# Seven plain pairs in the first two FFNs, and the sums of a part's first two pairs made in the down projection before it

**Profile.** The page is one execution under the profiler, slowest core; times in us unless marked ns, Lnnn a source line. Parts: engine busy times, 40 slices in busy tenths (PEclk is TensorE's granted clock), DMA queues, the critical chain, the costliest instruction groups (busy, mean ns, idle before and its releaser), DMA issues.

```text
span 2870.3 us, 42000 instructions
## 1 busy us (share of the span) xinstructions
PE 2782.4 (97%) x16287; PEld 2423.6 (84%) x16287; DVE 1728.1 (60%) x2519; ACT 1492.5 (52%) x2387; POOL 1640.6 (57%) x930
## 2 busy tenths in 40 slices
PE   9999999999999999999999999789999999999998
PEld 7877777898998787789898978678989878889897
DVE  6767528485665593848485646746727556376372
ACT  6546536464545683646363544635526446455362
POOL 5435557565657577656565758526646542375554
PEclk9999999999999999999999999999999999999999
DMA  4211222233233222223223333022233322132332
GB/s 148 81 61 58 70 78 97 96 102 103 96 99 98 72 92 92 88 88 104 98 94 103 96 88 110 8 67 95 93 106 107 91 90 74 60 101 85 110 99 86
DMA packets 88934, 257.32 MB, mean 90 GB/s; under 512 B 17441, under 2 KB 22689, under 8 KB 88737
## 3 DMA queue, kind: packets, MB, share of 16 engines
q1 hardware_dynamic: 77600, 252.14, 27.3%
q10 hardware_dynamic: 11136, 2.49, 0.5%
HBM read 248.30 MB, written 2.10 MB: 87 GB/s over the span
## 4 chain that ended last, share of the span: by engine, by line
PE 70%; DVE 16%; ACT 4%; issue 4%; POOL 3%; DMA 1%; DVEq 0%; SPq 0%; ACTq 0%; POOLq 0%
PE bank L452 9%; PE bank L454 9%; PE bank L453 9%; PE bank L1570 8%; PE bank L1571 8%; PE bank L1572 8%; DVE bank L1941 2%; POOL wlo L3537 1%; PE bank L484 1%; PE bank L489 1%; PE bank L485 1%; DVE bank L2002 1%; DVE bank L1999 1%; DVE w_sy L1952 1%; PE bank L1007 1%
## 5 line engine op out<-in xcount | busy, mean ns | idle before, releaser
L3537 POOL TENSOR_TENSOR wlo<-raw,whi 128x1024 fp32r<-128x1024 f32 (+3 forms) x214 | 471.4, 2211 | 527.6 <-ACT whi L397 520.0
L397 ACT ACTIVATE whi<-raw 128x1024 fp32r<-128x1024 f32 (+3 forms) x494 | 459.1, 933 | 480.6 <-DMA raw<-in_f_dn 188.7
L452 PE MATMUL bank<-h_hi,whi 128*128 128x512 f32 x864 | 341.5, 395 | 2.2 <-ACT xbc L1216 2.2
L1840 POOL TENSOR_TENSOR wlo<-raw,whi 128x1024 fp32r<-128x1024 f32 (+1 forms) x112 | 258.5, 2324 | 138.1 <-ACT whi L397 138.1
L454 PE MATMUL bank<-h_hi,wlo 128*128 128x512 f32 x864 | 336.4, 389 | 0.0
L453 PE MATMUL bank<-h_lo,whi 128*128 128x512 f32 x864 | 336.3, 389 | 0.0
L1850 POOL TENSOR_TENSOR wlo<-raw,whi 128x1024 fp32r<-128x1024 f32 x84 | 202.5, 2410 | 146.4 <-DVE w_sy L1952 68.3
L452 PE MATMUL bank<-w_act_hi,whi 128*128 128x512 f32 x648 | 252.8, 390 | 1.7 <-POOL wlo L1840 1.3
L454 PE MATMUL bank<-w_act_hi,wlo 128*128 128x512 f32 x648 | 252.2, 389 | 0.0
L453 PE MATMUL bank<-w_act_lo,whi 128*128 128x512 f32 x648 | 252.1, 389 | 0.0
L1855 POOL TENSOR_TENSOR wlo<-raw,whi 128x512 fp32r<-128x512 f32 x84 | 109.0, 1298 | 192.5 <-DVE bank L1941 192.5
(11 more groups left out here) (589 smaller groups left out, 7965.1 us busy)
## 6 DMA issues: line engine op xcount, KB each, us to landing
raw<-in_f_up SPq DMA_DIRECT2D x216, 512.0 KB, 3.3
raw<-in_f_dn SPq DMA_DIRECT2D x64, 512.0 KB, 3.4
raw<-in_f_dn SPq DMA_DIRECT2D x32, 384.0 KB, 3.0
raw<-in_ssd_xbc SPq DMA_DIRECT2D x22, 512.0 KB, 3.3
raw<-in_lru_in SPq DMA_DIRECT2D x20, 512.0 KB, 3.4
raw<-in_ev_in SPq DMA_DIRECT2D x20, 512.0 KB, 3.6
raw<-in_f_dn SPq DMA_DIRECT2D x32, 320.0 KB, 3.0
raw<-in_ssd_z SPq DMA_DIRECT2D x16, 512.0 KB, 3.4
```

The costliest lines, as they stand in the source:

```text
L397: act.activation(whi[:, s, first:WIDTH[u]], raw[:, s, first:WIDTH[u]], ACT.Copy).then_inc(hi_done, 1)
L452: pe.matmul(out, wh, hi, start=kt == 0, stop=False)
L1840: pool.tensor_tensor(wlo[:, s, 0:WIDTH[u]], raw[:, s, 0:WIDTH[u]], whi[:, s, 0:WIDTH[u]].bitcast(F32), ALU.subtract).then_inc(split_done, 1)
L3537: pool.tensor_tensor(wlo[:, s, 0:n], raw[:, s, 0:n], whi[:, s, 0:n].bitcast(F32), ALU.subtract)\
```

**Timings so far.**

| | before |
|---|---|
| time, median of 3 runs (us) | 2876.74 (2876.02 to 2877.19) |
| profiled execution (us) | 2872.08 |
| its span (us) | 2870.3 |
| PE busy | 2782.4 us, 97% of the span |
| PEld / DVE / POOL / ACT busy | 84% / 60% / 57% / 52% |
| mean granted clock of PE | 0.989 |
| chain that ended last | PE 70%, DVE 16%, ACT 4%, issue 4%, POOL 3% |

**Computes.**

```python
def conv_ffn(u, w_up, conv_w, conv_b, w_down):          # first two FFNs, D_FF = 4096
    hcv = causal_dwconv(u @ w_up, conv_w, conv_b)
    g = hcv[..., :D_FF]
    v = hcv[..., D_FF:]
    return (gelu(g) * v) @ w_down

def conv_ffn_2(hn, w_in, conv_w, conv_b, w_out):        # last two FFNs, D_FF_2 = 2816
    a, u = jnp.split(hn @ w_in, 2, axis=-1)
    a = causal_conv(a, conv_w) + conv_b                 # three taps
    return (silu(a) * u) @ w_out
```

**Change tried.** In the two gelu FFNs (taps == 2) part 0 has seven plain pairs instead of six; the two silu FFNs keep six. The slot of a value tile is counted from the first seven pair. The sums for the first seven pair of part 0 move from before the plain pair PLAIN - 2 to behind the convolution of pair PLAIN - 3 in the gelu FFNs. In parts after the first, of all FFNs, the sums of the first two pairs (before: of the first) are made in the down projection before them, at tiles KD - 3 and KD - 2 (KD is 8), their low parts at tiles KD - 3 and KD - 1. ACT takes the copies of products (act_p7 and act_p1) earlier at a part's first pairs, and POOL takes low parts in another order: the last weight low parts of the plain pairs between the token ones, and the low parts of the first three units of the down projection each ahead of the low part of an activation.

```diff
-            PLAIN = 6
             count = made = 0
             def __init__(self, *args):
                 super().__init__(*args)
                 self.m = gelu_places if self.taps == 2 else silu_places
+                self.PLAIN = 7 if self.taps == 2 else 6
                 self.parts = range(len(self.pairs))
...
                 return 0 if g < v else 1
+            def v_slot(self, j):
+                return (j + self.PLAIN) % 2
+
             def value(self, a, j):
-                return self.m.v[:, j % 2, :] if self.seven(a, j) else plain_v[0 if j < 5 else 1][:]
+                return self.m.v[:, self.v_slot(j), :] if self.seven(a, j) else plain_v[0 if j < 5 else 1][:]
...
                 act.activation(self.m.sx_hi[q][:, 512:1024], s_bank[:, 1 - self.v_place(a, j), :], ACT.Copy).then_inc(s_uhi.sem, 1)
+            def act_sums(self, act, a, j):
+                self.act_v(act, a, j)
+                self.act_uu(act, a, j)
+                self.act_y(act, a, j)
+
             def act_p7(self, act, a, j):
                 m_p7.wait(act, self.n(a, j) + 1)
                 if self.apart(a, j - 2):
                     act.wait_ge(self.cv, self.v0 + 2 * (j + self.prev[a] - 1))
-                act.activation(self.m.v[:, j % 2, 256:512], self.gz(a, j)[0], ACT.Copy).then_inc(r_p7.sem, 1)
+                act.activation(self.m.v[:, self.v_slot(j), 256:512], self.gz(a, j)[0], ACT.Copy).then_inc(r_p7.sem, 1)
...
                         t_raw.wait(act, 4 * self.t0 + 4)
                         t_lo.wait(act, 7 * self.t0 + 3)
-                    if j == self.PLAIN - 2:
-                        self.act_v(act, 0, self.PLAIN)
-                        self.act_uu(act, 0, self.PLAIN)
-                        self.act_y(act, 0, self.PLAIN)
+                    if j == self.PLAIN - 2 and self.taps == 1:
+                        self.act_sums(act, 0, self.PLAIN)
                     self.act_tap(act, 0, j)
...
                         self.t_high(act, 1)
                     self.act_gate(act, 0, j)
+                    if j == self.PLAIN - 3 and self.taps == 2:
+                        self.act_sums(act, 0, self.PLAIN)
                     if j < self.PLAIN - 2:
...
                         if j >= 2 and j - 2 >= first - 1:
                             self.act_gate(act, a, j - 2)
-                        if j < last:
+                        ahead = a > 0 and j == 0
+                        if j < last and not ahead:
                             if self.taps == 2:
                                 u = self.highs(u, up.u0 + 2 * j + 4)
+                            if j == first + 1:
+                                self.act_p7(act, a, j)
                             self.act_v(act, a, j + 1)
                             u = self.highs(u, up.u0 + 2 * j + 4)
+                            if j == first:
+                                self.act_p1(act, a, j)
                             self.act_y(act, a, j + 1)
-                        if j > first:
+                        if j > first and (j > first + 1 or j == last):
                             self.act_p7(act, a, j)
                         if j >= 2 and j - 2 >= first - 1:
                             self.act_out(act, a, j - 2)
-                        self.act_p1(act, a, j)
+                        if j > first or j == last or ahead:
+                            self.act_p1(act, a, j)
                         u = self.highs(u, up.u0 + 2 * j + RING)
                         if j < last:
-                            self.act_uu(act, a, j + 1)
+                            if not ahead:
+                                self.act_uu(act, a, j + 1)
                         else:
...
                         nxt = self.up[a + 1].u0
                         u = self.highs(u, nxt + 2)
-                        self.act_v(act, a + 1, 0)
+                        self.act_sums(act, a + 1, 0)
                         u = self.highs(u, nxt + 3)
-                        self.act_y(act, a + 1, 0)
+                        self.act_sums(act, a + 1, 1)
                         u = self.highs(u, nxt + 4)
-                        self.act_uu(act, a + 1, 0)
                     else:
...
                 self.lows(pool, u0 + 11, u0 + 12)
                 self.b_low(pool, 2)
-                for n in (3, 1, 2, 4):
-                    self.t_low(pool, n)
+                self.t_low(pool, 3)
+                self.lows(pool, u0 + 12, u0 + 2 * self.PLAIN - 1)
+                self.t_low(pool, 1)
+                self.lows(pool, u0 + max(12, 2 * self.PLAIN - 1), u0 + 2 * self.PLAIN)
+                self.t_low(pool, 2)
+                self.t_low(pool, 4)
                 for a in self.parts:
...
                     if self.taps == 2:
                         u = self.dn[a].u0
-                        if self.apart(a, last - 2):
-                            self.low(pool, a, last - 2)
-                        self.lows(pool, u, u + 2)
-                        self.low(pool, a, last - 1)
-                        self.low(pool, a, last)
+                        for k in range(3):
+                            self.lows(pool, u + k, u + k + 1)
+                            if self.apart(a, last - 2 + k):
+                                self.low(pool, a, last - 2 + k)
                         if a < len(self.pairs) - 1:
-                            self.lows(pool, u + 2, self.up[a + 1].u0)
+                            self.lows(pool, u + 3, self.up[a + 1].u0)
                     elif a == 0:
...
                 self.norm.stat.inverse_ready(dve)
                 for j in range(self.PLAIN - 1):
-                    if j == self.PLAIN - 2:
+                    if j == self.PLAIN - 2 and self.taps == 1:
                         self.sums(dve, 0, self.PLAIN)
...
                         self.low_u(dve, 0, self.PLAIN)
                     self.conv(dve, 0, j)
+                    if j == self.PLAIN - 3 and self.taps == 2:
+                        self.sums(dve, 0, self.PLAIN)
                     if j < 3:
...
                         self.low(dve, 0, self.PLAIN - 2)
                     for j in range(first, last + 1):
-                        if j < last:
+                        ahead = a > 0 and j == 0
+                        if j < last and not ahead:
                             self.sums(dve, a, j + 1)
                         if j >= 2 and j - 2 >= first - 1:
                             self.gated(dve, a, j - 2)
                         if j > first:
                             self.c21(dve, a, j - 1)
-                        if j < last:
+                        if j < last and not ahead:
                             self.low_v(dve, a, j + 1)
                         if j >= 2 and j - 2 >= first - 1 and not self.apart(a, j - 2):
                             self.low(dve, a, j - 2)
                         if j > first:
                             self.c11_c12_c22(dve, a, j - 1)
-                        if j < last:
+                        if j < last and not ahead:
                             self.low_u(dve, a, j + 1)
                         if j:
                             self.conv(dve, a, j - 1)
                     self.gated(dve, a, last - 1)
                     self.c21(dve, a, last)
-                    if self.taps == 1:
+                    if not self.apart(a, last - 1):
                         self.low(dve, a, last - 1)
...
                         if final and between is not None:
                             between(t)
-                        if not final and t == KD - 2:
-                            self.sums(dve, a + 1, 0)
-                            self.low_v(dve, a + 1, 0)
-                            self.low_u(dve, a + 1, 0)
+                        if not final and t >= KD - 3:
+                            if t < KD - 1:
+                                self.sums(dve, a + 1, t - KD + 3)
+                            if t != KD - 2:
+                                self.low_v(dve, a + 1, t // (KD - 1))
+                                self.low_u(dve, a + 1, t // (KD - 1))
...
             u = squares(u, stage["ssd_out"], post0.stat, ffn_pre0.stat)
             ffn0.pool(pool, u)
-            u = squares(ffn0.dn[-1].u0 + 2, ffn0.dn[-1], ffn_post0.stat, norm1.stat)
+            u = squares(ffn0.dn[-1].u0 + 3, ffn0.dn[-1], ffn_post0.stat, norm1.stat)
             u = lows(u, l_in[0][0].u0 + RING)
...
             u = squares(u, stage["lru_out"], post1.stat, ffn_pre1.stat)
             ffn1.pool(pool, u)
-            u = squares(ffn1.dn[-1].u0 + 2, ffn1.dn[-1], ffn_post1.stat, norm2.stat)
+            u = squares(ffn1.dn[-1].u0 + 3, ffn1.dn[-1], ffn_post1.stat, norm2.stat)
             first, doubled, input_matrix, powers = s5_pool(pool)
```

(6 more changed lines are left out.)

**Outcome.** Faster: a run takes 0.86% less time than it did.

The changed kernel took 2850.76 us (median of four runs, 2848.18 to 2853.96) against 2876.38 us for the kernel before (median of four): a ratio of 0.9914 (95% interval 0.9897 to 0.9931), 25.6 us less. The profiled executions differ by 23.9 us of span (2870.3 to 2846.4).

The account below looks back on a forecast made before the run. The prediction took TensorE to bound the kernel. From 2876.7 us it took 21 (16 at the gelu FFNs' switches, about 5 at later parts), giving 2856; it took 2857 us, range 2850 to 2868.

Parts of the forecast that it names:

- The switch gains 8 us in each gelu FFN: Switch from plain to seven pairs: 8.7 us lost less 0.6 us added, 8 us for each gelu FFN, 16 in all.
- 8.7 us of waits and slow clock: At each gelu FFN's switch: waits of 4.3 and 0.9 us, then about 3.5 us from a clock of 0.84.
- the dearer plain pair: Gelu part 0: a plain pair costs 10.8 us, a seven pair 10.2, so 0.6 us is added for each FFN.
- the switch comes out nearly without a wait: First seven pair's weights ready at about 499 us, wanted at about 498.5; the clock should stay up.
- The later parts give 5 us: Gelu FFNs' later parts: earlier sums and copies remove most of 3.2 us for each FFN, about 5 in all.
- 1.8 + 1.4 us for copies: TensorE's waits for copies at the three later parts of a gelu FFN, 3.2 us for each FFN.
- The strongest way to the other side: GpSimd's longer queue stops TensorE at the switch, clock falls, gain gone: 2884 us; slower by over 0.2% had chance 0.05.

**Why the total came out as forecast and its terms did not.**

The forecast was 2857 us, range 2850 to 2868; measured were 2850.8, at the range's lower edge. The direction and the mechanism held: the kernel was losing TensorE time at the switch from plain to seven pairs and at the start of later parts, and the change took most of that away. That the total came out near the forecast is in part luck, since the errors of its two terms nearly cancel.

The measured gain has two main causes of nearly equal size, each shown by taking its edit back. The seventh plain pair, with its sums and low parts where the change put them, shortened part 0 from 77.8 and 78.2 us to 73.0 in the two gelu FFNs, 9.9 us; with six plain pairs and all else changed part 0 took 77.9 and 78.2 us again and the kernel 2858.3 us instead of 2850.8. The sums made ahead shortened the eight pairs of seven products of a later part from 83.44 to 81.82 us, 9.8 us in six; with these sums late again they took 83.16 us, and with ScalarE's copies late and the sums ahead they kept 81.81.

- **The switch gains 8 us in each gelu FFN.** Over-sized: 4.8 and 5.1 were measured. The forecast set 8.7 us of waits and slow clock in the kernel before against 0.6 us for the dearer plain pair. The arithmetic of the two kinds of pair held (a plain pair costs about half a microsecond more), and the clock stayed at 1.00 over the 22 us where it had been 0.84. The step that failed is "the switch comes out nearly without a wait": TensorE waited 1.10 us for the bank, 0.37 for the weights' low part and 0.52 more, 2.7 us together from start to start of its matmuls.

  The forecast took each operation at its usual duration and placed GpSimd's longer queue only against TensorE. That queue now ran beside VectorE's sums of weights, which took 3.37 and 2.04 us, and the low part that frees the bank and ScalarE's high part of the next unit both stand behind those sums. With two of GpSimd's token low parts moved behind them the sums took 1.23 and 0.69 us and part 0 took 71.1 us: 1.9 us of the shortfall in each FFN, shown.

  Another 0.75 us is the third wait, which no engine's lateness makes: part 0 has one seven pair left, and in it TensorE's next product needs ScalarE's copy of the one just ended (in the kernel after the copy ended at 504.45 us and TensorE went on at 504.55). The rest, 0.5 us in the first FFN, is the forecast's 8.7 us itself: by the starts of its matmuls the kernel before lost 8.2 us there, as 0.9 us of waiting inside the slow stretch had been counted as slow clock too; in the second FFN it lost 8.6.
- **The later parts give 5 us.** Under-sized: 9.8 us in their seven pairs and 1.9 in the down projections. The forecast took TensorE's idle times in the first FFN before the change, 1.8 + 1.4 us for copies, as what these waits cost in each FFN. From start to start a wait costs more. Two lines of TensorE's timeline of the kernel before:

```profile
565.62 0.28 PE L1572 MATMUL bank<-w_b_hi,w_sy_lo 128*128 128x256 f32 x1
566.50 0.36 PE L1570 MATMUL bank<-w_t_hi,w_sy_hi 128*128 128x256 f32 x1 [0.59 <-ACT w_tg L1713]
```

The idle is 0.59 us, but the starts lie 0.88 us apart where neighbours are 0.12 apart: 0.76 us lost. The second wait of each part lost about as much, 0.7 us, and the two together make 1.5 of the 1.6 us that a part gained. GpSimd's new order of low parts was not priced at all; with the old order put back the down projections of later parts took 44.00 instead of 43.55 us and those behind part 0 about 1.05 us more.
- **The silu FFNs had no term.** They did change: the earlier copies save 1.3 us in each one's first part (111.0 us, and 112.2 as before with the copies in the old order), and the sums made ahead cost 0.6 and 0.7 us in each one's second part (100.8 us without them, 101.3 and 101.5 with), where TensorE had waited 0.2 us at most before.
- **The strongest way to the other side** was that GpSimd would stop TensorE long enough at the switch for the clock to fall, 2884 us. GpSimd's queue did delay the switch, by way of VectorE, but waits of 1.2 us and less left the clock at 1.00.

So 16 + 5 = 21 us was forecast and 25.6 measured: the first term was too large by 6, the second too small by nearly 7, and the silu FFNs add 1.8. The stages add up to 23.4 of the 23.9 us between the traces; beside the experiments the kernel before took 2873.7 us, so about 2 of the 25.6 us may be scatter of the kernel before.

**What to carry to other kernels.**

When an engine with slack is given more work, look at what runs beside it and not only at who waits for it: here two of GpSimd's operations cost TensorE 1.9 us at each switch by slowing VectorE. Price a TensorE wait by the distance of its matmuls' starts, not by the idle time that the waits view shows; here 0.59 us of idle was 0.76 us lost, and behind the 4.3 us waits at the two switches the lower clock cost 2.5 and 3.3 us more. A wait at a hand-over may have been carried along from earlier work: with only the copies earlier a part's seven pairs took 83.16 us of 83.44 and the wait showed a pair later, with the sums earlier 81.8 and no wait. Where a wait's named releaser ended long before the wait did, look for what ended last: here it was a copy that TensorE itself had released.

**What the runs showed of the hardware.**

VectorE's operations with both inputs in SBUF were held up by GpSimd's: 3.37 and 2.04 us beside GpSimd's subtractions, 1.23 and 0.69 without, while a sum with one input in PSUM took 0.69 us both ways; GpSimd's own two took 5.73 us where single ones took 2.4 each. The Trainium skill states this in "SBUF — State Buffer", section "Who interferes with whom": a VectorE instruction with two SBUF inputs contends with a GpSimd instruction that reads SBUF, since its second input comes by the shared port. The traces here agree with that, in which operations were hit as well.

The clock, which fell behind the 4.3 us waits (0.84 over 22 us) at the switch and not behind those of 1.2 us and less there, also fell where the change touches nothing. In the norm ahead of the first gelu FFN, windows of the kernel before and of the kernel after, columns as in the earlier trace rows:

```profile
411.00:415.00 4.00, 2.68 (x23) 2.51 (x22) 0.87 (x2) 1.76 (x4) 1.80 (x1) 1.00 0.39 131
```

```profile
411.00:415.00 4.00, 2.68 (x16) 2.54 (x16) 0.47 (x2) 1.16 (x4) 1.20 (x1) 0.69 0.37 131
415.00:419.00 4.00, 4.00 (x14) 3.32 (x13) 2.71 (x4) 0.69 (x1) 0.00 (x0) 0.50 0.02 4
```

TensorE was busy for the same 2.68 us of the 4, and the granted clock went to its lower level (1.2 GHz) in one execution and not in the other. It fell there in five of the seven traces of this study, and no run here shows what decides it. Such stretches are probably one reason why the four runs of the kernel after lie between 2848.2 and 2854.0 us; terms of 1 us were therefore read from stages here.
